# A hybrid decoder layer on eight cores: the last six expert rows gathered as halves, with features cut in quarters

## The diff under test

- Features are assigned to the two array halves by quarters: the first 64 partitions hold quarters 0 and 2, the others quarters 1 and 3. So the first 256 columns of `h1`, `h2`, `sg` are the left 512 features, the last 256 the right ones.
- The last six v rows are gathered as twelve halves of 2 KB a row, six left ones first. The sums go into two banks. The left half of `h2`, its transposes and the gate products of the left features stand between the products of the right halves.
- The convolution's part of the output projection is cut into the same halves, in two banks.
- The square sum of `h2` is taken in two halves; the tables for the root and for the sigmoid are loaded by small activations ahead of their use.
- The product with `w_pl_proj` moves behind the scores of all query heads and has its own weight tile, loaded after attention, not in gather buffers 8 and 9.
- Means, token sums, head sums and key scores, so far products with 128 columns of weights, are cut in two with 64 columns each.

```diff
+NS = 6
@@ helpers
         def queries_used(e, j):
-            e.wait_ge(w_used, 4 + (0, 2, 3, 3)[j])
+            e.wait_ge(w_used, 3 + (0, 1, 2, 2)[j])
...
+        def chunk(half, c):
+            return 4 * (c // 2) + 2 * half + c % 2
+        def part_no(i, a):
+            return (len(GATHERS) - 1) * TOP + i + a * NS
@@ sync
-                        for i in range(PLE // P):
-                            sp.dma_start(gbuf[:, LATE_P + i], stream[PP0 + i]).then_inc(xo_p_in, 16)
...
+            sp.wait_ge(att_mm, 1)
+            for i in range(PLE // P):
+                sp.dma_start(layer_w[:, i], stream[PP0 + i]).then_inc(xo_p_in, 16)
@@ gpsimd
-                for i in range(TOP):
+                for i in range(TOP - NS if (rows, j) == GATHERS[-1] else TOP):
...
                     elif m == LATE_Q:
-                        layer_used(pool)
+                        queries_used(pool, 0)
...
+            for a in range(2):
+                for i in range(TOP - NS, TOP):
+                    m = part_no(i, a)
+                    gather_free(pool, m)
+                    pool.indirect_dma_start(
+                        gbuf[:, m % GBUF, a * S:(a + 1) * S], None, expert_v,
+                        bass.IndirectOffsetOnAxis(ap=idx[:, JH - 1, i:i + 1], axis=0), element_offset=a * S,
+                    ).then_inc(g_in[m % GBUF], 16)
@@ scalar
             act.activation(h2T[:, :, 0:2], by_half(ps[:, QTBANK[0], 0:2 * P]), ACT.Copy).then_inc(h2T_front, 1)
+            act.activation(junk[:, 0:2 * P], h2[:, 0:2 * P], ACT.Square, accum_out=sq[:, 0:1]).then_inc(h2sq_done, 1)
+            root(r2[:], epsc[:, 0:1])
             act.wait_ge(h2_done, 2)
-            act.activation(junk[:, 0:S], h2[:], ACT.Square, accum_out=sq[:, 0:1]).then_inc(h2sq_done, 1)
+            act.activation(junk[:, 2 * P:S], h2[:, 2 * P:S], ACT.Square, accum_out=sqb[:, 0:1]).then_inc(h2sq_done, 1)
             act.wait_ge(h2_mm, 1)
             root(r2[:], ps[:, 3, 0:1]).then_inc(h2_sd, 1)
+            act.activation(junk[:, 0:1], epsc[:, 0:1], ACT.Sigmoid)
@@ vector
-            for part in halves:
-                dve.scalar_tensor_tensor(h1[:, part], ps[:, 1, part], rgrp[:, 1:2], wk[:, part], ALU.mult,
+            for n, part in enumerate(halves):
+                dve.wait_ge(pc_mm, n + 1)
+                dve.scalar_tensor_tensor(h1[:, part], ps[:, 1 + n, 0:2 * P], rgrp[:, 1:2], wk[:, part], ALU.mult,
                                          ALU.add).then_inc(h1_done, 1)
...
             for n, part in enumerate(halves):
-                dve.wait_ge(peer_done, 1)
-                dve.tensor_tensor(h2[:, part], ps[:, 5, part], h1[:, part], ALU.add).then_inc(h2_done, 1)
+                dve.wait_ge(peer_done, n + 1)
+                dve.tensor_tensor(h2[:, part], ps[:, PEER[n], 0:2 * P], h1[:, part], ALU.add).then_inc(h2_done, 1)
@@ tensor
             def mean(dst, matrix, src, chunks):
                 for c in range(chunks):
-                    last = pe.matmul(dst, matrix[:], src[:, c], start=(c == 0), stop=(c == chunks - 1))
+                    for h in range(2):
+                        part = slice(h * OWN, (h + 1) * OWN)
+                        last = pe.matmul(dst[part], matrix[:, part], src[:, c], start=(c == 0), stop=(c == chunks - 1))
...
-            project(1, 1, ycp)
+            pe.wait_ge(xtok_done, 1)
+            project_conv(ycp)     # for n in 2, c in 4, h in 2: 256 columns into bank 1 + n; pc_mm after each n
...
                 for r in range(2):
-                    pe.matmul(key_scores(j, r), qp[:, j % 2, r], keys[:, r], start=True, stop=True).then_inc(sc_mm, 1)
+                    for h in range(2):
+                        own = slice(h * OWN, (h + 1) * OWN)
+                        last = pe.matmul(key_scores(j, r)[own], qp[:, j % 2, r, own], keys[:, r], start=True, stop=True)
+                    last.then_inc(sc_mm, 1)
...
-                    for h in range(2):
-                        last = pe.matmul(ps[h * OWN:(h + 1) * OWN, 5], dg[:, j % 2, i], gbuf[:, m % GBUF, h * S:(h + 1) * S],
-                                         start=(j == 0 and i == 0), stop=end)
-                    last.then_inc(peer_done if end else peer_mm, 1)
-
-            to_features(h2, QTBANK, h2_done, h2T_mm)
+                    for a in range(2):
+                        for h in range(2):
+                            at = (2 * a + h) * 2 * P
+                            last = pe.matmul(ps[h * OWN:(h + 1) * OWN, PEER[a], 0:2 * P], dg[:, j % 2, i],
+                                             gbuf[:, m % GBUF, at:at + 2 * P], start=(j == 0 and i == 0), stop=False)
+                    last.then_inc(peer_mm, 1)
...
+            left = [(group, c, half) for c in range(2) for half in range(2) for group in range(2)]
+            for n in range(NS):
+                part_product(n, 0)
+            part_product(0, 1)
+            h2_features(0)
+            part_product(1, 1)
+            part_product(2, 1)
             pe.wait_ge(gw_done, KC)
             pe.wait_ge(pp_done, 1)
+            pe.wait_ge(h2T_front, 1)
+            gate_products(*left[0])
+            part_product(3, 1)
+            gate_products(*left[1])
+            gate_products(*left[2])
+            part_product(4, 1)
+            gate_products(*left[3])
+            gate_products(*left[4])
+            gate_products(*left[5])
+            part_product(5, 1)
+            gate_products(*left[6])
+            h2_features(1)
+            gate_products(*left[7])
+            pe.wait_ge(h2T_back, 1)
             for group in range(2):
-                for c in range(CC):
...
+                for c in range(2, CC):
                     for half in range(2):
...
+                        last = gate_products(group, c, half)
+                        if (group, c, half) == (0, 2, 1):
+                            pe.wait_ge(h2sq_done, 2)
+                            pe.matmul(ps[:, 3, 0:2], both[:], sq[:], start=True, stop=False)
+                            pe.matmul(ps[:, 3, 0:2], both[:], sqb[:], start=False, stop=True).then_inc(h2_mm, 1)
                 last.then_inc(gate_mm, 1)
```

More of the change, by code:

```diff
@@ L52 @@
 RC, RA, RQ2, RQ1, RQ3 = WO0, WO0 + CC, WO0 + 2 * CC, WO0 + 3 * CC, WO0 + 5 * CC
-LATE_Q, LATE_P = 4, 8
+LATE_Q = 4
+NS = 6
 C_LNMIX, C_LNFFN, C_LNPL, C_YA = 0, KC, 2 * KC, 3 * KC
@@ L91, in hybrid_layer @@
         sq = sb("sq", [P, 2])
+        sqb = sb("sqb", [P, 2])
         rstd = sb("rstd", [P, OWN])
@@ L192, in hybrid_layer @@
         ov = sb("ov", [P, 2, CC, OWN])
+        layer_w = sb("layer_w", [P, PLE // P, D])
         cols_in, wf_in, xo_p_in, late_in = (sem(n) for n in ("cols_in", "wf_in", "xo_p_in", "late_in"))
@@ L236, in hybrid_layer @@
                              "sgT_mm", "ov_steps", "out_done"))
-        rms_sd, krr_sd, qrr_sd, ln_sd, conv_sd, ya_sd, h1_sd, h2_sd = (
-            sem(n) for n in ("rms_sd", "krr_sd", "qrr_sd", "ln_sd", "conv_sd", "ya_sd", "h1_sd", "h2_sd"))
+        rms_sd, kq_sd, ln_sd, rgrp_sd, h1_sd, h2_sd = (
+            sem(n) for n in ("rms_sd", "kq_sd", "ln_sd", "rgrp_sd", "h1_sd", "h2_sd"))
+        pc_mm = sem("pc_mm")
         def tile_in(e, s):
@@ L260, in used_no @@
                 return 1
-            return 2 if s >= RA else 3
+            return 2
         def used(e, s):
-            e.wait_ge(w_used, used_no(s))
+            if RC <= s < RA:
+                e.wait_ge(pc_mm, 2)
+            else:
+                e.wait_ge(w_used, used_no(s))
         def queries_used(e, j):
-            e.wait_ge(w_used, 4 + (0, 2, 3, 3)[j])
+            e.wait_ge(w_used, 3 + (0, 1, 2, 2)[j])
         def layer_used(e):
-            e.wait_ge(w_used, 5)
+            e.wait_ge(w_used, 6)
         def freed(e, s):
@@ L294, in gather_no, with quarters, chunks_by_half @@
             return GATHERS.index((rows, j)) * TOP + i
+        def chunk(half, c):
+            return 4 * (c // 2) + 2 * half + c % 2
+        def quarters(row):
+            return row.rearrange("p (a h k) -> p h a k", a=2, h=2)
+        def chunks_by_half(row):
+            return row.rearrange("p (a h b) -> p h a b", a=2, h=2)
+        def part_no(i, a):
+            return (len(GATHERS) - 1) * TOP + i + a * NS
         def gather_free(e, n):
@@ L318, in hybrid_layer @@
         QUERIES, QTBANK = ((0, 0), (2, 0), (0, 2 * P), (0, 0)), (7, 1)
-        TBANK, SGBANK, GBANK = (6, 7), (4, 6), (0, 2)
+        TBANK, SGBANK, GBANK, PEER = (6, 7), (4, 5), (0, 2), (5, 6)
         SCBANK = ((3, 4), (5, 5), (3, 3), (4, 4))
@@ L372, in _ @@
                     sp.dma_start(pown[:], pT_own).then_inc(late_in, 16)
+            sp.wait_ge(att_mm, 1)
+            for i in range(PLE // P):
+                sp.dma_start(layer_w[:, i], stream[PP0 + i]).then_inc(xo_p_in, 16)
             sp.wait_ge(ov_steps, 2)
-            sp.dma_start(out.rearrange("p (h c) t -> p h c t", h=2)[:, :, 2:4], ov[:, :, 2:4]).then_inc(out_done, 16)
```

(123 more changed lines are left out.)

## The computation

```python
xn = rmsnorm(h, ln_mix);  z = xn @ w_in                     # q, k, v, forget logits, GLU halves
y_attn = forgetting_attention(q, k, v, logf)
y_conv = conformer_conv(glu_a, glu_g, conv_w, conv_b, conv_ln_g, conv_ln_b)
y = concatenate([rmsnorm(y_attn, attn_out_norm), rmsnorm(y_conv, conv_out_norm)])
h = h + y @ w_out
# peer_ffn: 8 heads, top 16 of 128x128 product keys each -> 128 experts per token
h = h + einsum('ck,ckd->cd', gates * gelu(einsum('ckd,cd->ck', expert_u[idx], xn)), expert_v[idx])
gate = sigmoid(rmsnorm(h, ln_pl) @ w_pl_gate)
h = h + gate * (p @ w_pl_proj)                              # all f32; D = 1024, S = 512
```

## Baseline

| what | us |
|---|---|
| time, median of 3 (344.29 to 350.27) | 347.94 |
| the profiled execution's own time | 341.83 |
| its span on the slowest core, core 1 | 340.0 |
| spans of the other cores | 331.2 to 339.2 |
| TensorE busy in it | 197.6 |
| GpSimd busy in it | 183.2 |
| VectorE busy in it | 178.0 |
| share of DMA in the chain that ended last | 40% |

### Profiler output for the unedited kernel

How to read it: one execution, slowest core, us unless ns; L and a number is a source line. 1 busy time by engine, 2 the same in 40 slices (tenths; PEclk the granted TensorE clock), 3 DMA queues, 4 the chain that set the end, 5 groups by cost and what they waited for, 6 DMA issues and landing times.

```text
span 340.0 us, 3151 instructions; the slowest of 8 cores (331.2 to 340.0 us)
## 1 busy us (share of the span) xinstructions
PE 197.6 (58%) x1109; PEld 101.3 (30%) x1109; DVE 178.0 (52%) x381; ACT 78.7 (23%) x124; POOL 183.2 (54%) x172
## 2 busy tenths in 40 slices
PE   8899899999989840039500097500000047756785
PEld 8686547688646320013100021100000001101133
DVE  2568435984436759995277790058887750000011
ACT  3693254562713031062000152000000000000022
POOL 7337004593003873867788886546886874752000
PEclk9999989999999995559955569975555559999998
DMA  7999984999797999999999999999999999999301
GB/s 161 302 359 345 341 275 139 329 336 299 254 304 268 263 325 326 319 306 327 328 328 317 330 325 316 335 321 332 325 308 344 324 321 334 325 312 345 123 8 33
DMA packets 29312, 98.71 MB, mean 290 GB/s; under 512 B 3184, under 2 KB 4080, under 8 KB 29296
## 3 DMA queue, kind: packets, MB, share of 16 engines
q0 software_dynamic: 18432, 67.12, 60.5%
q1 hardware_dynamic: 10448, 31.00, 28.2%
q10 hardware_dynamic: 416, 0.39, 0.3%
HBM read 98.23 MB, written 0.26 MB: 290 GB/s over the span
## 4 chain that ended last, share of the span: by engine, by line
DMA 40%; PE 27%; DVE 11%; POOL 10%; SPq 6%; issue 5%; ACT 0%; DVEq 0%; POOLq 0%
DMA gbuf<-u_in,idx 19%; DMA gbuf<-v_in,idx 15%; POOL gbuf L451 10%; DMA raw<-stream_in 6%; DVE junk L951 5%; SPq L369 4%; PE ps L1277 4%; PE ps L1092 3%; PE ps L1001 2%; PE ps L1003 2%; PE ps L1293 2%; PE ps L1002 2%; PE ps L1211 2%; PE ps L1161 2%; PE ps L1099 1%
## 5 line engine op out<-in xcount | busy, mean ns | idle before, releaser
L1277 PE MATMUL ps<-gbuf,dg 128*64 128x512 f32 x256 | 71.4, 664 | 130.3 <-DMA gbuf<-v_in,idx 76.6
L951 DVE SCALAR_TENSOR_TENSOR junk<-gbuf,xn 128x1024 f32<-128x1024 f32 x64 | 78.5, 1226 | 53.2 <-DMA gbuf<-u_in,idx 50.5
L451 POOL DMA_INDIRECT gbuf<-u_in,idx x64 | 71.7, 1120 | 52.8 <-DVE idx L910 27.3
L451 POOL DMA_INDIRECT gbuf<-v_in,idx x64 | 72.5, 1133 | 33.7 <-issue 14.1
L1277 PEld LDWEIGHTS ps<-gbuf,dg 128*64 128x64 f32 x256 | 15.5, 146 | 185.5 <-issue 69.5
L433 POOL TENSOR_TENSOR prod<-uT,colc 128x992 f32<-128x992 f32 x8 | 20.0, 2540 | 27.2 <-DVE uT L781 23.2
L631 ACT ACTIVATE gel<-dot 128x16 f32<-128x16 f32 x4 | 0.9, 216 | 115.7 <-DVE junk L951 115.7
L1001 PE MATMUL ps<-whi,xlo 128*128 128x512 f32 x64 | 25.4, 397 | 1.3 <-DVE wlo L691 1.2
L979 DVE TENSOR_TENSOR h<-ps,h 128x256 f32<-128x256 f32 x2 | 0.8, 420 | 48.4 <-PE ps L1277 48.4
L1003 PE MATMUL ps<-whi,xhi 128*128 128x512 f32 x64 | 25.0, 390 | 0.0
L1002 PE MATMUL ps<-wlo,xhi 128*128 128x512 f32 x64 | 24.9, 390 | 0.0
(11 more groups left out here) (247 smaller groups left out, 288.7 us busy)
## 6 DMA issues: line engine op xcount, KB each, us to landing
raw<-stream_in SPq DMA_DIRECT2D x39, 512.0 KB, 13.9
gate_w<-gate_in SPq DMA_DIRECT2D x4, 1024.0 KB, 11.4
gbuf<-stream_in SPq DMA_DIRECT2D x6, 512.0 KB, 9.4
xr<-xT_in SPq DMA_DIRECT2D x3, 512.0 KB, 11.9
gbuf<-u_in,idx POOLq DMA_INDIRECT x64, 15.0
gbuf<-v_in,idx POOLq DMA_INDIRECT x64, 16.2
raw<-stream_in SPq DMA_DIRECT2D x2, 256.0 KB, 6.2
xo<-x_own SPq DMA_DIRECT2D x1, 384.0 KB, 12.5
```

Source lines behind the costliest of these rows:

```text
L451: pool.indirect_dma_start(gbuf[:, m % GBUF], None, expert_u if rows == "u" else expert_v, bass.IndirectOffsetOnAxis(ap=idx[:, j, i:i + 1], ...
L951: dve.scalar_tensor_tensor(junk[:], gbuf[:, m % GBUF], 1.0, xn2[:], ALU.mult, ALU.mult, accum_out=dot[:, j, i:i + 1]).then_inc(dot_done, 1)
L1277: last = pe.matmul(ps[h * OWN:(h + 1) * OWN, 5], dg[:, j % 2, i], gbuf[:, m % GBUF, h * S:(h + 1) * S], start=(j == 0 and i == 0), stop=end)
```

## Timing with the edit

Run time went down by 0.8%.

The changed kernel is a little faster: the ratio to the kernel before is 0.992, with a 95% interval of 0.989 to 0.995, over 42 runs of each. Of the 345.07 us that the kernel before took as the median of its 42 runs this is 2.9 us, with 1.8 to 4.0 us as the interval. The changed kernel's own median is 340.03 us (334.93 to 349.11).

What follows compares the result with a forecast made beforehand. Bounds at the end: TensorE waiting for gathers up to the last expert row, then a 9.2 us serial tail. Tail -3.6, front -0.8 and half gathers +0.8 sum to -3.6 us: 344.3 us, range 338.5 to 349.5.

Steps and rivals of the forecast that it cites:

- The serial tail: Behind the last product, up to the last sigmoid: 5.6 us in place of 9.2, a gain of 3.6 us.
- Gate work in the wait for the right halves: At the end: of 64 gate records (about 7.2 us), half need left features alone; most run before the last right half lands.
- The price of twelve half gathers: Last six rows, gathered as twelve halves: 0.94 us per issue and slower short packets, a loss of 0.8 us.
- The strongest way to the other side: Last gathers: a half takes as long as a whole, twelve cost 7.5 us more, kernel about 351 us; no separate chance given.
- The front: Between the convolution's projection and first queries: early left half of h1 cuts the gap from 1.7 to about 0.9, gaining 0.8 us.
- The small products in column halves: Small products cut into column halves: counted as nothing.
- The moved layer product: Layer product moved behind the scores: counted as nothing.

## Review

### Why the prediction was right in the sum, and where its steps missed

The forecast was a gain of 3.6 us, 1.0% of the time; measured was a ratio of 0.992 (0.989 to 0.995), or 2.9 us. The forecast time of 344.3 us started from 347.94 us, the median of three runs, where 42 runs have 345.07; it lies 4.3 us above the measured median of 340.03.

The main cause of the measured gain lies at the end: with the last six rows gathered as halves, the left half of `h2` is added, transposed and copied before the last right half lands. So gate products of the left features fill the gap behind the last product in which TensorE waited for addition, transposes and copy, and six pairs of them run even before it. From the last landing to the end of the span it takes 12.8 us in place of 14.8. With the last rows gathered whole again and all gate products behind them, the rest as changed, it took 14.3, so 1.5 of the 2.0 us are the halves; how the separate banks, the tables loaded ahead and the stores share the other half microsecond is not shown. At the front two smaller cuts start the gathers earlier by 0.7 us each: the small products in column halves (from attention to the convolution's projection 7.6 us in place of 8.3), and the left half of `h1` that is ready early (from the projection to the first queries 4.66 in place of 5.36). Together, with 0.2 us lost in the last gathers, this makes 2.0 - 0.2 + 0.7 + 0.7 = 3.2 us, inside the interval of the measured gain.

- **The serial tail** was to shrink from 9.2 us to 5.6, counted from the end of the last row's product to the start of the last sigmoid. It took 330.78 - 324.9 = 5.9 us, so the gain is 3.3 and not 3.6. Right. Another 0.3 us that no term held lie behind that start: 4.5 us to the end before, 4.2 after.
- **Gate work in the wait for the right halves.** Most of the gate products that need left features alone were to run before the last right half lands. This step failed: it took for granted that TensorE has time between the right halves for them. The halves land about 0.65 us apart (the pitch of the left products in the chain of waits) and the product of one takes 0.43 us, so six leave 1.3 us; the six pairs of gate products that stand there, at 0.43 us each, and the transposes of the left half need 3 us. What doesn't fit pushes the last product back: when the last half landed at 322.2 only about two of the eight left pairs had run, its product started at 324.3 with TensorE busy throughout, and the addition came 2.8 us behind the landing. With all gate products moved behind the last product the addition came 0.7 us behind the landing, and from the landing to the end it took 13.2 us in place of 12.8. So running the six pairs early is worth only 0.4 us: of the tail's gain of 3.3 us, about 1.6 are lost again ahead of it, since the last product of before started at once when its row landed.
- **The price of twelve half gathers** was put at 0.8 us, for more issues and shorter packets. This term was too large: it was 0.2 to 0.3 us, as with the last six rows gathered whole 7.53 to 7.57 us lay between the landing of the row ahead of them and the last landing, and with halves 7.8. The page "DMA: Bandwidth & Descriptors" of the Trainium skill, section "Anatomy of one DMA", fits one DMA by 2.0 us and its bytes at 436 GB/s; by that an estimate for twelve gathers of 256 KB, each waiting for the one ahead, is 31 us, and for six of 512 KB 19 us. With 7.8 and 7.55 us in the trace, gathers that stand in a queue don't pay the 2.0 us one by one.
- **The strongest way to the other side**, a half gather that takes as long as a whole one and makes the kernel slower at 351 us, fell by the same rows: the halves land 0.65 us apart, the whole rows 1.26.
- **The front** was put at 0.8 us for the left half of `h1`. It is 0.70 us, and went away when the convolution's projection was done in one piece again (5.37 us to the first queries). Right.
- **The small products in column halves** were counted as nothing, without a reason. This term was mis-sized: they give 0.7 us, as the stretch from attention to the projection went back from 7.6 to 8.3 us on every core with these products alone at 128 columns of weights again. Most of it is one mean, a product with 64 moving columns: 0.47 us in halves and 1.03 whole.
- **The moved layer product** was counted as nothing, and up to the first gather it was: from the first queries to the first gather 8.03 us before and 7.97 after, and 8.01 to 8.02 with the small products at 128 columns again.

The misses partly cancel in the sum, and that is luck: an end that gives 1.7 us where 2.8 (3.6 - 0.8) were forecast, and a front that gives 1.4 where 0.8 were. That the front's gain passes through the 200 us of gathers was taken for granted; with 6.9 us of delay put in front of them the cores took about 6 us longer, so most of it does.

### What to carry to other kernels

Before work is put into a wait, count the room: the pitch at which the data land less the work that each already brings, times their number. What doesn't fit is not hidden, it only moves to the other side of the last item; here that was more than half of it (1.7 of 3.0 us). Splitting the last transfers so that one half of the dependent chain can start early cost 0.2 to 0.3 us of 7.6 in a full queue, and it pays by what leaves the serial tail. A product with 128 columns of weights and few moving columns may be worth cutting in column halves if it stands in a serial chain: here one such mean fell from 1.03 to 0.47 us.

### What the hardware showed that was not expected

The last rows of before land 1.26 us apart on core 1, on quiet engines: the DMA share is 0.12, two of sixteen engines' time, and 49 GB/s. A few of the sixteen engines are behind the others, and a gather is whole only with the last of them: of the sixteen semaphore updates that the trace holds for the last gather, fourteen came by 318.70 and the last two at 324.44 and 325.24. This differs by core: on core 0 the sixteen are spread from 307.7 to 317.5. The page "DMA: Bandwidth & Descriptors" of the Trainium skill, section "Latency and other measured facts", says that DMA engines 7 and 15 are usually slower than the others, with a cause that it calls a guess. The two late updates on core 1 agree with it in number and the spread on core 0 doesn't; which engines they are no row here tells.

A product with 128 columns of weights and 64 moving columns held TensorE for 1.03 us over eight records, from its start to that of the next product, and in two column halves for 0.47 us over sixteen. With 128 moving columns, the key scores, the same cut took it from 0.65 us (104.23 to 104.88) to 0.49 us (103.18 to 103.67).
